# Expert units with rows gathered eight ahead, and static weights in three transfers each

**Trace summary.** One profiled execution on the slowest core, in us unless ns is written; L12 is line 12 of the kernel. 1 busy time (PEld: TensorE's weight loads), 2 busy tenths in 40 slices (PEclk: granted clock), 3 DMA queues, 4 the chain that ended last, 5 costly groups with the idle time before them and its releaser, 6 DMA issues.

```text
span 1377.3 us, 19356 instructions; the slowest of 8 cores (1360.4 to 1377.3 us)
## 1 busy us (share of the span) xinstructions
PE 992.0 (72%) x5881; PEld 511.6 (37%) x5990; DVE 686.3 (50%) x1246; ACT 463.1 (34%) x923; POOL 438.2 (32%) x469
## 2 busy tenths in 40 slices
PE   4889999998999996999996961535655566767000
PEld 2435555553444553444443541322332233334000
DVE  4735777772221686444447977312222223323698
ACT  3623454453112785222235860111111112222222
POOL 2014666663000442101003444422333334443000
PEclk9999999999999999999999875677787888889555
DMA  9893769999999999999999330699999999996795
GB/s 135 135 143 54 123 83 111 112 111 110 147 140 122 118 135 111 170 112 108 110 126 276 126 129 17 177 269 257 284 279 281 282 251 247 254 234 203 260 283 204
DMA packets 62404, 235.11 MB, mean 171 GB/s; under 512 B 14880, under 2 KB 19616, under 8 KB 53216
## 3 DMA queue, kind: packets, MB, share of 16 engines
q0 software_dynamic: 42448, 142.48, 65.3%
q1 hardware_dynamic: 19856, 91.38, 20.8%
HBM read 308.89 MB, written 95.94 MB: 294 GB/s over the span
## 4 chain that ended last, share of the span: by engine, by line
PE 45%; DMA 22%; DVE 12%; issue 11%; POOL 5%; ACT 4%; DVEq 0%; POOLq 0%; ACTq 0%; SPq 0%
DMA A<-x1d,ixt 19%; PE pb L500 8%; PE pb L1045 8%; PE pb L727 4%; PE pb L1061 4%; PE pb L732 4%; PE pb L1507 3%; PE pb L1526 3%; PE pb L806 2%; DVE ACC L1641 2%; PE pb L1497 2%; DVE ACC L1639 1%; DMA A<-x_own 1%; PE pb L855 1%; POOL M L702 1%
## 5 line engine op out<-in xcount | busy, mean ns | idle before, releaser
L500 PE MATMUL pb<-RING,A 128*128 128x512 bf16 x744 | 169.0, 379 | 5.4 <-ACT lnw L428 1.7
L1497 PE MATMUL pb<-identb,A 128*128 128x128 bf16 x504 | 48.0, 252 | 153.4 <-DMA A<-x1d,ixt 151.1
L1681 POOL DMA_DIRECT2D wb<-w_exp x96 | 51.6, 539 | 238.0 <-DVE M L1092 139.6
L1568 DVE COPY A<-pb 128x1024 bf16<-128x1024 bf16 x63 | 43.3, 688 | 148.3 <-PE pb L1497 143.2
L500 PEld LDWEIGHTS pb<-RING,A 128*128 128x128 bf16 x768 | 73.6, 98 | 90.1 <-issue 9.3
L1497 PEld LDWEIGHTS pb<-identb,A 128*128 128x128 bf16 x504 | 37.3, 113 | 159.8 <-issue 159.8
L1507 PE MATMUL pb<-RING,A 128*128 128x512 bf16 x327 | 90.6, 421 | 5.3 <-DMA RING<-wb 3.4
L1086 DVE TENSOR_TENSOR ACC<-pb,ACC 128x512 bf16<-128x512 f32 x64 | 44.1, 691 | 91.4 <-PE pb L1061 81.7
L1578 DVE TENSOR_TENSOR A<-pb,A 128x256 bf16<-128x256 f32 x63 | 26.8, 425 | 121.5 <-ACT A L1548 113.4
L1072 ACT ACTIVATE ACC<-pb 128x512 f32<-128x512 f32 x64 | 37.9, 597 | 120.2 <-PE pb L1045 114.5
L1466 POOL DMA_INDIRECT yd<-M,iyt x43 | 43.4, 1009 | 103.8 <-DVE M L1585 88.1
(11 more groups left out here) (293 smaller groups left out, 2092.5 us busy)
## 6 DMA issues: line engine op xcount, KB each, us to landing
wb<-w_exp POOLq DMA_DIRECT2D x96, 512.0 KB, 24.7
RING<-wb SPq DMA_DIRECT2D x32, 1536.0 KB, 31.9
A<-yd SPq DMA_DIRECT2D x32, 512.0 KB, 6.2
RING<-w_early POOLq DMA_DIRECT2D x15, 1024.0 KB, 39.4
y_out<-M SPq DMA_DIRECT2D x16, 512.0 KB, 7.4
A<-x_own SPq DMA_DIRECT2D x14, 512.0 KB, 7.0
ACC<-w_early POOLq DMA_DIRECT2D x6, 1024.0 KB, 27.9
A<-x_ownT POOLq DMA_DIRECT2D x4, 1024.0 KB, 24.8
```

The lines of the kernel that those rows point to most:

```text
L500: ins = e.matmul(PB[pr][:, hf * 512:(hf + 1) * 512], lhsT=xT[:, k, t * 128:(t + 1) * 128], rhs=wv[:, k, :], start=(k == 0), stop=(k == 7))
L1497: ins = e.transpose(out=tp6[:, k, :], in_=XG[u % NXG][:, k * 128:(k + 1) * 128], identity=identb[:])
L1681: e.dma_start(out=wb[rows, cols], in_=w_exp[rows, cols]).then_inc(s_wc[ei // 8], 16)
```

**Old kernel.**

- median of 3 runs: 1382.23 us (1377.94 to 1388.79)
- the profiled execution: 1378.88 us
- span of its slowest core (core 4): 1377.3 us
- spans of the eight cores: 1360.4 to 1377.3 us
- TensorE busy: 992.0 us (72%)
- VectorE busy: 686.3 us (50%)
- ScalarE busy: 463.1 us (34%)
- GpSimd busy: 438.2 us (32%)
- software DMA queue (GpSimd): 142.48 MB, 65.3% of 16 engines' span
- hardware DMA queue (SyncE): 91.38 MB, 20.8% of 16 engines' span
- gathers of x1d in the chain that ended last: 19% of the span

**Reference program.**

```python
gate = (grp_onehot[:, :, None] * w_in_grp[:, None, :]).astype(h.dtype)  # (T, G, E), 2 nonzeros per token
out = jnp.zeros_like(t)
for g in range(N_GROUPS):
    a = jnp.einsum('td,edf->tef', t, w_gate[g])
    b = jnp.einsum('td,edf->tef', t, w_up[g])
    act = jax.nn.silu(a) * b * gate[:, g, :, None]
    out = out + jnp.einsum('tef,efd->td', act, w_down[g])
...
x = layer_norm(ALPHA * x + moe, ln2_w[l], ln2_b[l])
```

**Change tried.** The gathers of rows run NXG = 8 units ahead in place of six; in the start-up loop those of units 3 to 7 come before the first dynamic weights. A static unit's weights come in three transfers of 2048 columns (4 KB a partition) each, in place of one of 6144 (12 KB); the semaphore that tells of them counts 48 a unit.

```diff
@@ landed_unit
             if units[u][0] == "s":
-                return s_we[k], 16 * len([v for v in range(k, u + 1, PERIOD) if units[v][0] == "s"])
+                return s_we[k], 48 * len([v for v in range(k, u + 1, PERIOD) if units[v][0] == "s"])
@@ sp_expert
             if u >= PERIOD:
                 e.wait_ge(s_dn, u - PERIOD + 1)
-            e.dma_start(out=exp_place[u % PERIOD], in_=wb[ei * 128:(ei + 1) * 128, :]).then_inc(s_we[u % PERIOD], 16)
+            for i in range(3):
+                cols = slice(i * 2048, (i + 1) * 2048)
+                e.dma_start(out=exp_place[u % PERIOD][:, cols], in_=wb[ei * 128:(ei + 1) * 128, cols]).then_inc(s_we[u % PERIOD], 16)
@@ pool_prog
             e.wait_ge(s_idx, 3)
+            for u in range(3, NXG):
+                pool_gather(e, u)
             for u in range(6):
-                if u >= 3:
-                    pool_gather(e, u)
                 pool_dyn(e, u)
             for u in range(NU + 1):
                 if u > 0:
                     pool_dyn(e, u + 5)
-                if u + 6 < NU:
-                    pool_gather(e, u + 6)
+                if u + NXG < NU:
+                    pool_gather(e, u + NXG)
                 if u > 0:
                     pool_scatter(e, u - 1)
```

**Effect.** The kernel now needs 0.62% more time.

The changed kernel is slower: median 1390.13 us against 1382.52 us for the kernel before (20 runs each on one chip). The ratio is 1.0062, 95% interval 1.0044 to 1.0080, which is 8.6 us (6.1 to 11.1) of 1382.5. Some executions of either kernel fall into a slower state of the chip; the medians hold them and the ratio leaves them out, so it is not quite the quotient of the medians.

The account below looks back on a forecast made before the run. The prediction took the DMA engines' transfers to bound the expert stage, as the bytes stay, so only idle time could be won: 15 us less 1 us at the start, 14 us off, giving 1368 us, range 1350 to 1386.

Parts of the forecast that it names:

- the start order was taken for 1 us: Expert stage start: five gathers ahead of the first dynamic weights, 1.25 MB, 5 us at 257 GB/s, perhaps 1 us seen.
- The gain of 15 us from idle DMA time: Expert stage: DMA engines idle 25 us of 395, of which 60%, 15 us, was estimated to be won.
- slots would be refilled sooner: Expert stage: eight units of lead let the down projection run and free the next weight slot sooner; no separate size.
- most of the wait for gathers would turn into a wait for weights: TensorE, expert stage: most of 142.6 us becomes waiting at the gate-up product of u+5, whose weights landed hardly earlier.
- was put at no cost: Static weights: 4 KB packets cost no rate, 326 GB/s in the last stage against 320 GB/s for 12 KB ones.
- The hope that short static packets would let the gathered rows pass: Expert stage: shorter static packets should let the gathers' 2 KB rows pass sooner, a shift of the same bytes.
- The strongest way to the slower side: Expert stage: small static packets lose turns to 12 KB dynamic rows, static units come late; with longer start, 1392 us.

**Why the prediction was wrong.**

The prediction said 1368 us, 14 us faster; the kernel took 1390.13 us, 8.6 us slower by the ratio, and outside the range of 1350 to 1386.

**The main cause: the start order was taken for 1 us and costs about 6.** The new start order sends the gathers of units 3 to 7 before the first dynamic weights. The prediction counted these five gathers as 1.25 MB or 5 us, and let perhaps 1 us of it be seen. With this order alone changed, lead and transfers as before, the ratio was 1.0044 (1.0029 to 1.0059), 6.2 us of 1399; with the lead of eight added and the static weights still whole it was 1.0045 of the 1.0062 of the change. (The split, the second cause below, makes nearly as much by itself.) The step missed two links. Gathers alone flow near 120 GB/s at that point and not at 257, so the five take twice the time. And the third unit's gate-up product, which on core 1, the slowest, waited 12.57 us for its weights, holds back in TensorE's order the first down projection; until that ends no weight slot is free, GpSimd stands 18.87 us, and the DMA engines are idle for some six of 40 us. As means of the eight cores, 5.1 of the first 40 us passed at under 30 GB/s where it was 2.0, and 7.79 MB were moved where it was 9.36. That this is not made up later, the stage being bound by its transfers, is an inference that the sizes bear out: 1.57 MB at 258 GB/s is 6.1 us of the stage's 8.2, and with the start order alone changed 1.20 MB were missing, 4.7 us, and the stage was 4.6 us longer.

**The gain of 15 us from idle DMA time did not come.** The prediction read shares of 0.96, 0.98, 0.95 and 0.85 as 25 us of idle time, and took 60% of it for the longer lead. With the lead of eight and nothing else, the first gathers and weights in their old order, the ratio was 1.0006 (0.9988 to 1.0023). The share of the DMA engines from 930 to 1230 us was 0.951 there and 0.948 in the kernel before (means of 8 cores, on two chips): the lead fills no gap. The step that failed is that slots would be refilled sooner. A gather that comes earlier lets TensorE go on to a product whose weights have not landed, and it blocks there for as long: with the lead alone the wait for gathers was down to 12.0 us (mean of 8 cores, 136.1 in the kernel before), and the wait for dynamic weights stood at 142.0.

**The mechanism was read rightly in its other half.** The prediction said that most of the wait for gathers would turn into a wait for weights: 142.6 us became 6.4, and the wait for weights went from 3.4 to 149.5 us.

**The split, static weights in three transfers of 4 KB packets, was put at no cost, and it costs time.** The evidence was the rate of the hardware queue's own packets: 326 GB/s in a last stage in which it works alone, set against 320 in one in which it shares the engines. That rate hardly moved, as predicted: on core 1 the static bytes went at 307 GB/s before and at 308 after. But it does not tell the time of a stage with two queues. With the lead of eight and the old start, the split takes the ratio from 1.0006 to 1.0044, some 5 us; set against each other on their chip, the two kernels differ by 1.0034 (1.0017 to 1.0049). It does so inside the stage: with the static weights that are loaded ahead of it left whole, the ratio stayed at 1.0048. With the lead of six the split alone gave 1.0017 (0.9991 to 1.0043), which settles nothing. In the pair with the lead of eight, the two queues together moved 252.9 GB/s with whole transfers and 250.8 with split ones (930 to 1230 us, means of 8 cores); whether by slower packets or by gaps is open. The hope that short static packets would let the gathered rows pass failed as well: with the split alone TensorE still waited 144.0 us for them.

The Trainium skill, "DMA: Bandwidth & Descriptors", section "Queues, rings and completion order", states that each DMA engine takes turns between its queues by packets. The waits agree: when, with the lead of eight and the old start, static packets shrank from 12 KB to 4 KB, the dynamic weights' waits fell from 155.1 to 86.3 us and the static ones' rose from 5.6 to 64.8, on the slowest cores (142.0 to 94.9 and 9.2 to 52.9 as means of the eight). A turn that is a third as long would give the static queue less against the 12 KB rows of the dynamic weights, which kept their size. The packet of that section can hold several descriptors, while the profile counts each row of a partition by itself; that a turn became a third as long is therefore an inference, and no view shows the turns.

**The strongest way to the slower side was named with 1392 us**, short static packets that lose turns and a longer start, and the kernel took 1390. Both of its parts are seen, the waits for static weights and the longer start. That the number fits so well is in part luck: with whole static weights, and so no short packets, the new start and the longer lead alone had 1.0045 of the 1.0062, and the idle GpSimd behind the late down projection is not in it. Its size, 0.7% slower, lies within 1%, for which the prediction gave 0.43; the failing was to take the sum for likelier.

**What stays open.** The shares do not add up: start order 1.0044 and split 1.0038, each measured with the other part as before, would make 1.008, and the change is at 1.0062. Undoing the start order in the changed kernel brought it from 1.0062 to 1.0044 only, and undoing the split from 1.0062 to 1.0045, both with intervals that overlap and on other chips. So each cause is shown by itself, but how the 8.6 us divide between them in the changed kernel is not: either costs less there, as far as these ratios tell, than alone. That was not traced to its mechanism, nor was the split's lower rate.

**What to carry to other kernels.**

When a stage is bound by its transfers, a longer lead may only change which transfer is waited for, as it did here; look first whether the DMA engines have idle time that the waiting causes, and what an earlier arrival would then run into. At the start of such a stage, send first what the first freed buffer depends on: some 1.5 MB not moved in the first 40 us were still missing at the end, by the length of the stage. And a packet size is judged beside the queues that it shares the engines with, not from a stage where its queue is alone.

**What the runs showed of the hardware.**

- Gathers of rows alone kept the DMA engines 0.5 to 0.9 busy and moved only 61 to 152 GB/s in eleven slices of 1 us at the start of the stage; in the nine slices in which the 12 KB weight rows then flowed at full it was 283 to 385 GB/s (core 1 after, 872.5 to 883.5 and 884.5 to 893.5 us). The software queue's packets of 4 KB took 386 ns each from 867.5 to 884 us, its packets of 12 KB 561 ns from 884 to 895 us: three times the bytes in 1.5 times the time.
- Static weights in packets of 4 KB took as long for the same bytes as in packets of 12 KB, within 3% either way: three times 208 ns after and 635 ns before, three times 214 ns and 622 ns with the lead of eight and the old start (930 to 1230 us, means of 8 cores).
- Issuing nine static transfers of 512 KB in a row took SyncE's sequencer 27.3 us, three of 1.5 MB 2.0 us (lead of eight, old start, means of 8 cores), yet giving those 25 us back changed nothing that could be measured (1.0048 against 1.0044).
